# Issuing the expert-matrix loads as two halves, from two DMA queues, in a two-layer encoder

## What was changed

Chunks 8 to 92 of layer 0 and 24 to 92 of layer 1 (`in_halves`) now go as two loads of 1 MB, 8 KB per partition. SyncE issues the first half where it issued the whole chunk. ScalarE issues the second half, into its own queue, for w1 and w3 right after the exponential of the expert whose slots they take over, and for w2 before its copies of that expert's output. Both add 16 to the same semaphore, so what TensorE and VectorE wait for grows by 16 for each chunk in halves that the slot has had. Chunks outside these ranges go as before, from SyncE.

```diff
+        def in_halves(layer, c):
+
+            return RING * (1 + 2 * layer) <= c < LAST_C
+
+        def half_signals(layer, c):
+
+            mine = [(a, d) for a in range(2) for d in range(c % RING, CPE * NE, RING) if (a, d) <= (layer, c)]
+            return 16 * sum(in_halves(a, d) for a, d in mine)
...
+        def attn_loaded(c):
+
+            return 16 * (CPE * NE // RING + 1) + half_signals(0, CPE * NE - RING + c)
...
                     sp.wait_ge(used[j], it * BODY + (layer * NE + e + 1))
-                    load(c % RING, chunk_parts(layer, it * BODY + c // CPE, c % CPE), loaded[c % RING])
+                    if in_halves(layer, c):
+                        load_half(layer, c, 0, loaded[c % RING])
+                    else:
+                        load(c % RING, chunk_parts(layer, it * BODY + c // CPE, c % CPE), loaded[c % RING])
...
-                        pe.wait_ge(loaded[c % RING], (u0 + c // RING + 1 - ahead) * 16)
+                        pe.wait_ge(loaded[c % RING], (u0 + c // RING + 1 - ahead) * 16 + half_signals(layer, c))
...
+            def second_half(layer, e, j):
+
+                c = RING + CPE * e + j
+                if in_halves(layer, c):
+                    act_e.dma_start(ring[:, c % RING, 2048:4096], chunk_parts(layer, c // CPE, c % CPE)[:, 2048:4096])\
+                         .then_inc(loaded[c % RING], 16)
+
-            def group(s, layer, g, u, rounds, gates, gates_of, last=False):
+            def group(s, layer, g, u, rounds, gates, gates_of, last=False, refill=None):
                 for k in range(E4):
                     n1 = g * E4 + (k + 1)
                     act_e.wait_ge(s["gu"], n1)
                     act_e.activation(sg[:, 0, :, :], gu_ps[:, :, gates(k), :], ACT.Exp, scale=-1.0).then_inc(s["exp"], 1)
+                    if refill is not None:
+                        refill(k, 0)
+                        refill(k, 1)
                     gathered(s, layer, 1 - u, k, rounds + k + 1)
...
                     act_e.wait_ge(s["y"], n1)
+                    if refill is not None:
+                        refill(k, 2)
                     for i in (2, 3):
```

More of the change, by code:

```diff
@@ L835, in second_layer @@
                 transposes(1, 0)
-                u = CPE * NE // RING + 1
                 def matrix(c, kt):
@@ L846, in value_product @@
                     mm.then_inc(s_vp, 1)
-                pe.wait_ge(loaded[0], 16 * u)
+                pe.wait_ge(loaded[0], attn_loaded(0))
                 for j in range(4):
@@ L855, in second_layer @@
                 pe.wait_ge(s_hT[0], 3)
-                pe.wait_ge(loaded[1], 16 * u)
+                pe.wait_ge(loaded[1], attn_loaded(1))
                 value_product(1, hT[:, 4:8, 0:P], 1, 0)
@@ L881, in queries_keys @@
                             if h == 0 and kt % 4 == 0:
-                                pe.wait_ge(loaded[2 + 2 * i + kt // 4], 16 * u)
+                                pe.wait_ge(loaded[2 + 2 * i + kt // 4], attn_loaded(2 + 2 * i + kt // 4))
                             mm = pe.matmul(ps[:, h % 2, i * S:(i + 1) * S], matrix(2 + 2 * i, kt)[:, h * P:(h + 1) * P],
@@ L933, in project @@
                         if h % 4 == 0:
-                            pe.wait_ge(loaded[6 + h // 4], 16 * u)
+                            pe.wait_ge(loaded[6 + h // 4], attn_loaded(6 + h // 4))
                         pe.wait_ge(s_oTc, h + 1)
@@ L1082, in experts @@
                               it * (GPB * E4) + (layer * (NGRP + 1) + gg + 1) * E4,
-                              lambda k, gg=gg: int(swapped(gg * E4 + k)), layer * (NGRP - 1) + gg + 1, gg == NGRP - 1)
+                              lambda k, gg=gg: int(swapped(gg * E4 + k)), layer * (NGRP - 1) + gg + 1, gg == NGRP - 1,
+                              lambda k, j, gg=gg: second_half(layer, gg * E4 + k, j))
                 fb = more[layer]
@@ L1531, in _ @@
             ve.sem_inc(s_vsum, 1)
-            ve.wait_ge(loaded[1], 16 * (CPE * NE // RING + 1))
+            ve.wait_ge(loaded[1], attn_loaded(1))
             then(ve.tensor_tensor(w12, w22, w12, ALU.subtract))
```

## The program it belongs to

```python
x = x + mixer(rms_norm(x, norm_mix_g[i]))      # pool_mixer or diff_attention
h = rms_norm(x, norm_ffn_g[i])
x = x + hier_moe(h, ...)                       # both layers

# hier_moe: each token goes to its top 2 experts, weighted by its gates
def expert_block(args):
    xb, e = args
    a = jax.nn.silu(xb @ w1[e]) * (xb @ w3[e])   # w1, w3: (1024, 512) each
    return a @ w2[e]                             # w2: (512, 1024)
```

## Where the time went without the edit

| | before |
|---|---|
| median of 3 runs | 1078.86 us (1078.39 to 1081.75) |
| profiled execution, span | 1078.6 us |
| TensorE (PE) busy | 858.7 us (80%) |
| VectorE (DVE) busy | 363.1 us (34%) |
| ScalarE (ACT) busy | 228.0 us (21%) |
| bytes moved by DMA | 425.96 MB, mean 395 GB/s |
| SyncE's queue | 36660 packets, 424.68 MB, 93.6% of the 16 DMA engines' span |
| chain that ended last | PE 42%, DMA 41%, DVE 10% |

### One profiled run, no edit

The page is one execution under the profiler, slowest core; times in us unless marked ns, Lnnn a source line. Parts: engine busy times, 40 slices in busy tenths (PEclk is TensorE's granted clock), DMA queues, the critical chain, the costliest instruction groups (busy, mean ns, idle before and its releaser), DMA issues.

```text
span 1078.6 us, 18533 instructions
## 1 busy us (share of the span) xinstructions
PE 858.7 (80%) x8092; PEld 507.0 (47%) x8092; DVE 363.1 (34%) x866; ACT 228.0 (21%) x549; POOL 0.2 (0%) x4
## 2 busy tenths in 40 slices
PE   8996767678685967789999998989858676777785
PEld 6743434344343434444787464545434343434442
DVE  4642222322122322226466464233323222232323
ACT  3421111111111111113133342111111111111102
POOL 0000000000000000000000000000000000000000
PEclk9898988989898989999999999999989889898998
DMA  9999999999999999999911889999999999999995
GB/s 369 428 427 426 426 427 428 427 427 427 425 428 428 427 427 426 427 417 408 414 44 58 350 326 407 426 427 427 426 428 427 427 427 427 428 427 426 428 421 205
DMA packets 36749, 425.96 MB, mean 395 GB/s; under 512 B 3634, under 2 KB 4786, under 8 KB 11828
## 3 DMA queue, kind: packets, MB, share of 16 engines
q1 hardware_dynamic: 36660, 424.68, 93.6%
HBM read 423.62 MB, written 1.05 MB: 394 GB/s over the span
## 4 chain that ended last, share of the span: by engine, by line
PE 42%; DMA 41%; DVE 10%; issue 3%; ACT 2%; SPq 1%; ACTq 0%; DVEq 0%
DMA ring<-in_moe_w 41%; PE ps L583 13%; PE ps L638 7%; PE ps L883 5%; PE ps L718 5%; DVE work L1369 3%; PE ps L515 2%; PE ps L937 2%; DVE hT L1427 2%; PE ps L472 1%; DVE work L1377 1%; ACT work L1061 1%; PE ps L844 1%; PE ps L535 1%; SPq L346 1%
## 5 line engine op out<-in xcount | busy, mean ns | idle before, releaser
L583 PE MATMUL ps<-ring,work 128*32 128x256 f32 x4224 | 287.0, 432 | 140.3 <-DMA ring<-in_moe_w 126.9
L583 PEld LDWEIGHTS ps<-ring,work 128*32 128x32 f32 x4224 | 168.6, 124 | 268.5 <-issue 215.9
L1367 DVE TENSOR_SCALAR work<-work 128x128 f32<-128x128 f32 (+1 forms) x64 | 14.6, 229 | 476.0 <-ACT work L1061 476.0
L638 PE MATMUL ps<-ring,work 128*32 128x256 f32 x2016 | 121.4, 382 | 32.5 <-DVE work L1377 32.0
L1061 ACT ACTIVATE work<-ps 128x256 f32<-128x256 f32 x64 | 24.6, 384 | 503.8 <-PE ps L583 503.8
L515 PE MATMUL ps<-work,h_sb 128*128 128x256 f32 x512 | 129.3, 396 | 0.0
L1427 DVE COPY hT<-ps 32x512 f32<-32x512 f32 x112 | 76.4, 682 | 121.8 <-PE ps L638 121.1
L515 PEld LDWEIGHTS ps<-work,h_sb 128*128 128x128 f32 x512 | 93.0, 191 | 36.7 <-issue 26.3
L638 PEld LDWEIGHTS ps<-ring,work 128*32 128x32 f32 x2016 | 59.3, 109 | 90.9 <-DVE work L1377 55.8
L1073 ACT COPY hT<-ps 32x512 f32<-32x512 f32 x112 | 64.8, 579 | 110.3 <-PE ps L638 109.7
L1034 ACT ACTIVATE work<-ps,cst 128x256 f32<-128x256 f32 (+1 forms) x144 | 58.1, 461 | 103.9 <-PE ps L515 98.8
(11 more groups left out here) (195 smaller groups left out, 488.4 us busy)
## 6 DMA issues: line engine op xcount, KB each, us to landing
ring<-in_moe_w SPq DMA_DIRECT2D x182, 2048.0 KB, 32.0
ring<-in_moe_w SPq DMA_DIRECT2D x7, 1024.0 KB, 28.6
ring<-in_moe_w SPq DMA_DIRECT2D x14, 512.0 KB, 28.4
ring<-in_attn_wv SPq DMA_DIRECT2D x2, 2048.0 KB, 23.1
ring<-in_attn_wq SPq DMA_DIRECT2D x2, 2048.0 KB, 22.5
ring<-in_attn_wk SPq DMA_DIRECT2D x2, 2048.0 KB, 27.0
ring<-in_attn_wo SPq DMA_DIRECT2D x2, 2048.0 KB, 24.0
spare<-in_moe_w SPq DMA_DIRECT2D x1, 2048.0 KB, 23.6
```

Of the source, the lines that this page charges most:

```text
L583: mm = pe.matmul(gu_ps[SB * j:SB * (j + 1), b, :, :], xg[:, u, kt, b, k, :], w[:, :, kt, P * j:P * (j + 1)], start=(kt == 0 and b == 0), s ...
L638: mm = pe.matmul(y_ps[SB * i:SB * (i + 1), b, :], actT[:, b, SB * j:SB * (j + 1)], wj[:, 256 * i:256 * (i + 1)], start=(j == 0 and b == 0) ...
```

## A guess before measuring

The prediction took the weight stream, with DMA engines always busy at 427 GB/s, to bound the kernel. To 1079 us it added 7 us for 8 KB pieces at 423 GB/s, giving 1086 us, range 1074 to 1096.

## Timing with the edit

Run time went up by 1.2%.

The changed kernel took 1091.38 us (median of 4 runs, 1090.74 to 1095.75) beside 1079.13 us before: a ratio of 1.0116, with a 95% interval of 1.0100 to 1.0132. It is slower by 12.3 us. The profiled executions span 1078.6 us before and 1093.6 us after; the profiled one was the longest of the four after, so its trace shows 15.0 us where the medians show 12.3.

A forecast was written before the change was run, and what follows sets the result against it.

The forecast's parts named there:

- the stream bounds the kernel: From 240 to 360 and 720 to 1000 us, DMA engines are always busy at 427 GB/s; TensorE works 86.6 of 120 us.
- smaller pieces run slower: In one queue, 421 GB/s for layer 0's last chunks in halves and quarters, 408 for attention matrices in 4 KB rows.
- The size of that term: 152 chunks in halves, 747 us of streaming at 427 GB/s, become 7 us longer at 423, all on the end-setting path.
- extrapolation from the attention loads: One fixed cost per piece, taken from 427 and 408 GB/s, gives about 421 GB/s for 8 KB pieces.
- softened this to 423: Taken instead of 421 GB/s: attention loads read HBM in another pattern, and the other queue may hide part of the cost.
- the 152 of the sum: Count of chunks in halves: 84 in layer 0 and 68 in layer 1, or 747 us of streaming at 427 GB/s.
- The 421 GB/s that the prediction read from 450 to 480 us: Rate read where layer 0's last chunks go in halves and quarters, as evidence that smaller pieces in one queue run slower.
- two queues might hide the cost per piece: Strongest rival: engines kept fed between pieces, up to 11 us off 747, to 1068 us; chance 0.24 of over 0.3% faster.
- SyncE's 0.33 us per issue: SyncE's issues, 0.33 us each, lie ahead of a long backlog, so sharing them with ScalarE gains nothing.
- ScalarE's halves land first: SyncE's queue starts with eight whole chunks, so ScalarE's halves land ahead of their partners; still covers TensorE's bursts, given nothing.
- half of 33 us: Effective lead of loads shrinks perhaps this far, which should still cover TensorE's bursts; given nothing in the sum.
- the second queue costs nothing else: Only the 7 us of smaller pieces was charged; ScalarE's issues, some 0.33 us three times per expert, fit its idle time.

## Afterwards

### Why the prediction was right, and where two of its steps were off

**The main cause.** The kernel is 12.3 us slower (1079.13 to 1091.38), and some 10 of them come because pieces of 8 KB per partition stream more slowly than pieces of 16 KB, on a path that the weight stream sets. With both halves issued by SyncE into one queue, and ScalarE issuing nothing, the kernel took 1091.24 us beside 1080.89, 10.4 us more, and streamed at the same 420 to 421 GB/s as the change, where before it was 427. A chunk of 2.097 MB takes 4.91 us at 427 and 4.98 to 4.99 us at 421 to 420; over the 154 chunks in halves that is 10.8 to 12.6 us.

**That the stream bounds the kernel** held. The DMA engines stay fully busy before and after, TensorE works 84 to 87 of 120 us from 240 to 360 us, and the kernels with pieces of 8 KB and 4 KB became longer by about what their rates ask (10.4 us, and 32 to 34 us).

**That smaller pieces run slower** held, and it is the pieces, not the loads. Pieces of 16, 8 and 4 KB gave 427, 420 to 421 and 409 GB/s. Two loads per chunk with two 4 KB pieces each (1113.39 us beside 1079.18) streamed at 409 GB/s, the rate of four loads of one 4 KB piece each (1113.19 us), while two loads of 8 KB pieces streamed at 421. Each DMA engine moves 8 pieces of a chunk at 16 KB: 0.07 to 0.08 us more for 8 further pieces is 9 to 10 ns a piece, and at 4 KB, 5.13 - 4.91 us for 24 further ones is 9 ns again. The packets alone, 616, 314 and 163 ns each for 16, 8 and 4 KB, give some 12 ns. The Trainium skill, "DMA: Bandwidth & Descriptors", section "Why small descriptors are slow (HBM only)", names a fixed overhead per packet as one cause: the runs agree that a packet has a fixed cost, and show its size here, at pieces far above the few hundred bytes of the page's example. Whether it is the cost that the page means, they do not show.

**The size of that term was too small.** The prediction was 1086 us, 7 us over the kernel before, and 1091.38 us were measured. Its extrapolation from the attention loads gave 421 GB/s for 8 KB, and it softened this to 423, so 7 us, on the thought that those loads read HBM in another pattern and that the other queue might hide part of the cost. Neither correction was due: quarters of expert matrices stream at the attention loads' 408 to 409 GB/s, and the second queue hid nothing. Kept at 421, the term would have been about 11 us. The number of chunks was 154 (85 and 69) and not the 152 of the sum, which is worth 0.1 us. The 421 GB/s that the prediction read from 450 to 480 us as the rate of halves and quarters was not that: by the packets, two thirds of the bytes moved there (517 pieces of 16 KB, 310 of 8 KB, 387 of 4 KB) still came in whole chunks issued earlier. That it equalled the extrapolated rate is luck.

**That two queues might hide the cost per piece**, the strongest way to a faster kernel, did not happen: 420 to 421 GB/s with 8 KB pieces in one queue or in two, and 427 with 16 KB pieces in one queue or in two (whole chunks alternating between SyncE and ScalarE). The Trainium skill, "DMA: Bandwidth & Descriptors", section "Issuing engines are not separate DMA queues", says that loads from several engines run on the same 16 DMA engines and save only issue time; the rates of these runs agree. SyncE's 0.33 us per issue was never what the stream waited for.

**That ScalarE's halves land first** held; that this costs nothing did not. The packets of each queue, counted in their order, put ScalarE's halves in about 29 us after issue and SyncE's 33 us (240 to 440 us, medians). The profile's own figures for the changed kernel, 28.7 us for SyncE's and 34.3 us for ScalarE's, do not say the opposite: both halves signal one semaphore, and it gives the earlier signals to the load issued first. Where whole chunks alternate between the queues, and no slot is shared, ScalarE's landed 25.2 us after issue and SyncE's 35.2. The lead of a chunk did not shrink to half of 33 us: it is in 34.2 us after issue beside 33.6 before. But halves of later chunks come in ahead of the missing half of an earlier one, and TensorE runs later, as would follow from that: at its first products of the tenth expert of the first layer it is 4.0 us behind the kernel before, and 1.2 us with both halves in one queue (161.56, 157.59 and 158.81 us).

**That the second queue costs nothing else** missed a small term. With whole chunks alternating between the queues the kernel took 1090.53 us beside 1079.18 although its stream ran at 427 GB/s; with the last chunks of each layer left to SyncE alone it took 1079.45 beside 1079.23. The two queues get equal bytes, ScalarE's has the shorter backlog, and its loads overtake older ones of SyncE, while TensorE wants them in order. So TensorE runs behind all along (2 to 9 us in the first layer, mostly 7 to 8), catches up where the chunks come in order again, and else is left with work behind the last byte. The same effect on halves is smaller: the change's ratio is 1.0116 (1.0100 to 1.0132) and that of both halves in one queue 1.0096 (1.0079 to 1.0113), about 2 us apart, with intervals that overlap. In their profiled executions the last expert products end at 1084.2 and 1081.0 us, though the changed kernel's is the longest of its four runs. The lag of TensorE is there in the changed kernel's trace, but that it is what these 2 us are was not shown by a run of its own.

### What to carry to other kernels

When a stream of loads keeps all DMA engines busy, its rate depends on the size of the contiguous pieces and not on who issues them: halving the pieces from 16 to 8 KB cost 1.5% of the rate and going to 4 KB cost 4%, in one queue or in two. A stretch of the same trace with smaller pieces is a usable price, and it is better taken as it stands than softened; count its packets by size first, as loads issued in a stretch land some 30 us later here. If loads are spread over two queues all the same, they land out of order: let one queue carry the last loads before the consumer's end, in the order in which it wants them. And where loads from two queues add to one semaphore, its times do not say which of them landed.

### What was not expected of the hardware

Splitting a load by partitions is far worse than splitting it by columns. With SyncE loading partitions 0 to 63 and ScalarE 64 to 127 of each chunk, pieces still 16 KB, the stream fell from 427 to 273 GB/s and the kernel took 1592.05 us, with the DMA engines shown as fully busy: one packet of 16 KB took about 964 ns in place of 616. TensorE was busy 58.9 of 120 us from 240 to 360 us, and its mean granted clock there was 0.77 of 2.4 GHz, part of the stretch at each of its two levels, beside 0.90 before. The Trainium skill, "SBUF — State Buffer", section "Door 1: The DMA port swizzle (why `[64,N]` ≈ `[32,N]`)", says that partitions 0 to 63 reach only half of the 16 ports on which DMA writes arrive; "Can I just issue two DMAs to hit both halves?", on the same page, adds that two such loads at once do not make up for it. The run agrees in kind: the two streams together reached 64% of the full rate.

Two queues with equal service need not have equal latency. With whole chunks alternating, each queue moved half of the bytes from 240 to 360 us, yet ScalarE's loads landed 25.2 us after issue and SyncE's 35.2 us: SyncE's queue has the longer backlog all along, and equal shares do not shorten it. The order of landing is then not the order of issue. That this backlog comes from the whole chunks with which SyncE's queue starts fits the traces, but was not tried.
